# One joint table load in place of a dummy logarithm ahead of the reciprocal square roots

### What does this kernel compute?

```python
def rmsnorm(x, g):
    xf = x.astype(jnp.float32)
    xf = xf * lax.rsqrt(jnp.mean(xf * xf, axis=-1, keepdims=True) + EPS)
    return xf.astype(x.dtype) * g

def first_block(x, ...):
    ...
    for i in range(DEPTH):
        h = rmsnorm(x, norm_g[i, 0]) * (1.0 + scale) + shift
        y = short_conv_mixer(h, ...) if i % 2 == 0 else ssd_mixer(h, ...)
        x = x + gate * rmsnorm(y, norm_g[i, 1])
        ...
        h = rmsnorm(x, norm_g[i, 2]) * (1.0 + scale) + shift
        y = swiglu_ffn(h, f_w_in[i], f_w_out[i])
        x = x + gate * rmsnorm(y, norm_g[i, 3])
    return x

def second_block(x, ...):
    z = rmsnorm_2(x, g_mix) @ w_in
    ...                                    # two gated mixers; one norms each of 4 heads
    x = x + merged @ w_out
    x = x + hier_moe(rmsnorm_2(x, g_ffn), ...)
    x = x + sigmoid(rmsnorm_2(x, g_ple) @ w_pg) * (p @ w_ple)
    return rmsnorm_2(x, g_final)
```

### Which lines change?

The dummy logarithm and the wait ahead of it (`V.settle`, for the last signal of ScalarE's own stream) give way to an explicit load of the set `natural_log_exp_and_others`, which holds the logarithm and the exponential. `rsqrt` and all calls stay.

```diff
             def ln_table():
 
-                V.settle()
-                V.send(A(spare_a[:, :], epsc[:, :], ACT.Ln))
+                act.preload_act_table_set("natural_log_exp_and_others")
 
             def rsqrt(out_, in_, scale, sem):
 
                 V.link(A(out_, in_, ACT.Ln, bias=epsc[:, 0:1], scale=scale))
                 V.send(A(out_, out_, ACT.Exp, scale=-0.5), sem)
```

### What did one profiled run look like?

The page is one execution under the profiler, slowest core; times in us unless marked ns, Lnnn a source line. Parts: engine busy times, 40 slices in busy tenths (PEclk is TensorE's granted clock), DMA queues, the critical chain, the costliest instruction groups (busy, mean ns, idle before and its releaser), DMA issues.

```text
span 2764.5 us, 29856 instructions
## 1 busy us (share of the span) xinstructions
PE 2540.2 (92%) x11718; PEld 1916.5 (69%) x11718; DVE 1610.3 (58%) x1875; ACT 1211.5 (44%) x1279; POOL 117.8 (4%) x180
## 2 busy tenths in 40 slices
PE   3998999998999999789999899899789999999857
PEld 2786788885877776558888688778556666666535
DVE  6777665544667556453223345443378888888643
ACT  1323322224455545342222334442267777777532
POOL 1001000000000000000000100000011100110010
PEclk7999999999999999899999999999889999999979
DMA  7554455532222221112232232122389999999631
GB/s 260 183 183 152 153 175 174 177 110 65 77 61 77 77 77 61 46 61 92 92 106 84 84 96 77 54 76 84 132 301 376 378 374 375 375 376 379 227 118 54
DMA packets 332278, 447.70 MB, mean 162 GB/s; under 512 B 13936, under 2 KB 222732, under 8 KB 332172
## 3 DMA queue, kind: packets, MB, share of 16 engines
q1 hardware_dynamic: 323084, 416.84, 44.5%
q0 software_dynamic: 5344, 18.09, 2.0%
q10 hardware_dynamic: 3744, 11.27, 1.1%
HBM read 429.40 MB, written 16.78 MB: 161 GB/s over the span
## 4 chain that ended last, share of the span: by engine, by line
PE 86%; DVE 6%; issue 3%; ACT 3%; DMA 1%; POOL 0%; SPq 0%; POOLq 0%; DVEq 0%; ACTq 0%
PE pj L1851 19%; PE pj L1853 18%; PE pj L1852 18%; PE M L2051 4%; PE M L2053 4%; PE M L2052 4%; PE M L1841 3%; PE pj L2051 2%; PE pj L2053 2%; PE pj L2052 2%; PE M L1950 1%; DVE acc L1193 1%; DMA raw<-in_ada_w_dram 1%; PE M L2040 1%; ACT L780 1%
## 5 line engine op out<-in xcount | busy, mean ns | idle before, releaser
L1851 PE MATMUL pj<-h_hi,w_hi 128*128 128x512 f32 x1600 | 644.9, 403 | 34.6 <-DVE h_lo L1244 15.1
L1201 DVE TENSOR_TENSOR w_lo<-raw,w_hi 128x1024 fp32r<-128x1024 f32 (+1 forms) x300 | 358.5, 1228 | 501.8 <-ACT w_hi L770 501.1
L1852 PE MATMUL pj<-h_lo,w_hi 128*128 128x512 f32 x1600 | 628.1, 393 | 0.0
L1853 PE MATMUL pj<-h_hi,w_lo 128*128 128x512 f32 x1600 | 628.1, 393 | 0.0
L1493 DVE TENSOR_TENSOR ew_lo<-eraw,ew_hi 128x2048 fp32r<-128x2048 f32 x198 | 451.2, 2295 | 102.2 <-ACT ew_hi L906 102.0
L906 ACT ACTIVATE ew_hi<-eraw 128x2048 fp32r<-128x2048 f32 x198 | 378.8, 1917 | 144.9 <-PE pj L2053 63.5
L770 ACT ACTIVATE w_hi<-raw 128x1024 fp32r<-128x1024 f32 (+1 forms) x300 | 298.2, 1036 | 203.4 <-PE pj L1853 142.2
L1851 PEld LDWEIGHTS pj<-h_hi,w_hi 128*128 128x128 f32 x1600 | 303.9, 190 | 108.2 <-issue 45.8
L1853 PEld LDWEIGHTS pj<-h_hi,w_lo 128*128 128x128 f32 x1600 | 303.3, 190 | 65.8
L1852 PEld LDWEIGHTS pj<-h_lo,w_hi 128*128 128x128 f32 x1600 | 304.1, 190 | 63.1 <-issue 2.2
L2051 PE MATMUL M<-ew_hi,xgT_hi 128*64 128x512 f32 x528 | 211.2, 400 | 11.3 <-DVE xgT_lo L1498 6.4
(11 more groups left out here) (432 smaller groups left out, 3005.9 us busy)
## 6 DMA issues: line engine op xcount, KB each, us to landing
eraw<-in_w_dram SPq DMA_DIRECT2D x198, 1024.0 KB, 8.5
raw<-in_ada_w_dram SPq DMA_DIRECT2D x48, 1024.0 KB, 5.2
raw<-in_f_w_in_dram SPq DMA_DIRECT2D x44, 1024.0 KB, 5.0
raw<-in_w_in_dram SPq DMA_DIRECT2D x20, 1024.0 KB, 5.1
raw<-in_f_w_out_dram SPq DMA_DIRECT2D x16, 1024.0 KB, 5.2
raw<-in_m_w_in_dram SPq DMA_DIRECT2D x16, 1024.0 KB, 5.3
raw<-in_a_w_in_dram SPq DMA_DIRECT2D x12, 1024.0 KB, 5.2
y_rows<-ytok ACTq DMA_DIRECT2D x33, 256.0 KB, 5.6
```

The lines of the kernel that those rows point to most:

```text
L1201: V.send(TN(w_lo[:, q % 4, 0:z - b, :], raw[:, n % 3, b - s0:z - s0, :], w_hi[:, q % 4, 0:z - b, :].bitcast(F32), ALU.subtract), s("lo_rea ...
L1851: mm(o, wh, hi[:, k, :], start=k == 0, stop=False)
L1852: mm(o, wh, lo[:, k, :], start=False, stop=False)
L1853: ins = mm(o, wl, hi[:, k, :], start=False, stop=k == G["nk"] - 1)
```

### What were the times without the change?

| | before |
|---|---|
| median time of 3 runs | 2767.21 us (2766.16 to 2768.5) |
| span of the profiled execution | 2764.5 us |
| PE busy | 2540.2 us (92%) |
| DVE busy | 1610.3 us (58%) |
| ACT busy | 1211.5 us (44%) |
| chain that ended last | PE 86%, DVE 6%, issue 3%, ACT 3%, DMA 1% |

### What happened to the run time?

New time over old: 0.9942, so faster.

| | before | after |
|---|---|---|
| median time | 2767.23 us (4 runs) | 2752.02 us (2748.15 to 2752.69, 4 runs) |
| ratio, 95% interval | | 0.9942 [0.9929, 0.9954] |
| span of the profiled execution | 2764.5 us | 2750.9 us |
| ACT busy | 1211.5 us | 1182.8 us |
| PE busy | 2540.2 us | 2542.3 us |

15.2 us faster; 2752.0 us had been forecast. The profiled execution took 2752.69 us, the longest of its four runs; that of before, by its span, was one of the shortest of its own. So the two spans differ by only 13.6 us.

A forecast was written before the change was run, and what follows sets the result against it. Where the change acts, a serial chain was taken to bound the kernel, not an engine's throughput: 12 x 1.283 = 15.4 us plus 0.2 from 2767.2 gives 2751.6; forecast 2752.0 us, range 2747.0 to 2757.0.

The forecast's parts named there:

- the load between logarithm and exponential: Goes in 20 places; twelve, at eight norms of x and four of y, lie on the last-ending chain: 15.4 us.
- What a load costs: All ScalarE table loads in this kernel take 1283 ns, whichever line asks for them.
- The rival: Automatic placement still loads one set per function: nothing saved, about 0.7 us added per norm of y, near 2770 us; slower: 0.03.
- the dummies: 20 dummy logarithms, almost wholly under waits; on the chain only in first and last norm, some 0.1 us each.
- the eight group norms: The other eight of the 20 loads, in the groups' norms, run under matmuls and should give nothing.
- shorter pauses of TensorE may win a little in the matmuls after them: In the matmuls behind TensorE's pauses: a possible little win, given no size.
- the prediction's example: In the layer ending at 1206 us, loads of both norms, x and y, are on the chain with nothing beside them.
- The experts' weight stream: One load stands before the expert stage, whose weight stream may take it back, up to 1.3 us.

### Why was the prediction right, but for one step?

**The main cause: the load between logarithm and exponential stood on the critical chain twelve times, and the joint set takes it away.** TensorE has nothing to do while a norm of x or y is finished, and the chain that ended last before the change holds all twelve loads, so each load of 1.283 us there was 1.28 us of the kernel. The starts of logarithm and exponential were 2.00 us apart before and are 0.72 us apart after; twelve times 1.283 is 15.4 us, and the medians differ by 15.2 us (2767.23 to 2752.02). With the joint set loaded a second time between the two functions, all else as in the change, the kernel took 2767.49 us against 2766.75 us of before: the load alone brings back the whole gain. That the median met the forecast of 2752.0 us to 0.02 us is luck: the four runs lie between 2748.15 and 2752.69 us, and the clock of TensorE, below, moved single stages by up to 2 us either way.

**What a load costs.** The prediction took 1283 ns from the rows, with nothing added. The Trainium skill's page "ScalarE: Activation LUTs" (section "What ACT_TABLE_LOAD costs") gives the same 1283 ns and adds a drain of about 1380 ns, 2.66 us for each switch of sets; an estimate from that page is 12 x 2.66 = 31.9 us. The trace differs: the distance of the two functions fell by 2.00 - 0.72 = 1.28 us, so the measurement decides for the load alone.

**That the joint set counts as loaded.** The rival was that the automatic placement would go on loading a set for each function, near 2770 us. Its price was a little high: it let the logarithm's load hide in a wait of 0.56 us, but with the dummy gone that wait is 0.77 us, which leaves 0.5 us for each of the four norms of y, near 2769 us. It didn't happen: of 24 loads ahead of the exponential 4 were left, in the four head norms that prepare nothing. The same page (section "Table sets: the hidden batching unit") says that logarithm and exponential need one load with the joint set; the trace agrees, with 20 explicit loads for the 20 pairs. With the set of the logarithm alone named in the same place, all 24 came back and the kernel took 2766.5 us.

**That the dummies were worth next to nothing.** The forecast gave them 0.1 us each in the first and the last norm. With the dummy and its wait put back behind the joint load the kernel took 2751.46 us, against 2752.02 us without: no cost that can be seen. In the last norm, from the load to the first sum, 2736.70 to 2738.86 us before and 2723.83 to 2725.90 us after, it is the 0.1 us (2.16 to 2.07; with the dummy put back 2.17). In the first norm the first square follows 1.29 us behind the start of the load where it was 1.41 us, again 0.1 us; but in the six profiled executions the sixteen products behind it took from 8.63 to 10.07 us, which hides it in the time of the kernel.

**That the eight group norms give nothing.** With the old preparation left in them the kernel took 2749.99 us. In the trace the shift against before is -6.60 us at the exponential of one group norm and -5.34 us at the logarithm of the next: the 1.28 us is won and returned each time, as an idle ScalarE.

**The step that missed: "shorter pauses of TensorE may win a little in the matmuls after them".** In the second layer's norm of x, the prediction's example (its logarithm starts at 1202.97 us before), they lose. The products behind it ran for longer at the lower of TensorE's two levels of granted clock, 0.50 of full speed. Before, by stretch (start and end, length, then the busy time of PE, PEld, DVE, ACT and POOL; the figure behind POOL is the granted clock):

```profile
1208.00:1211.20 3.20, 3.13 (x8) 2.48 (x9) 3.20 (x6) 1.44 (x2) 0.00 (x0) 0.50 0.02 5
1211.20:1225.00 13.80, 13.80 (x62) 11.45 (x61) 10.00 (x13) 9.01 (x10) 0.00 (x0) 0.99 0.24 76
```

After, TensorE's first products and the one where the clock rose:

```profile
1200.75 0.76 PE L1850 MATMUL pj<-h_hi,w_hi 128*128 128x512 f32 x1 [3.86 <-DVE h_lo L1243]
1201.31 0.63 PE L1851 MATMUL pj<-h_lo,w_hi 128*128 128x512 f32 x1
...
1206.01 0.52 PE L1850 MATMUL pj<-h_hi,w_hi 128*128 128x512 f32 x1
1206.36 0.39 PE L1851 MATMUL pj<-h_lo,w_hi 128*128 128x512 f32 x1
```

The pause ahead of the first product had shrunk from 5.14 to 3.86 us, but the products started every 0.43 us until 1206.0 us, 5.3 us long, where before it was 3.1 us; then every 0.23 us. About five products more at the low level cost about 5 x 0.2 = 1.0 us, and the trace lost 1.04 us from this norm to the next (-7.32 to -6.28 us). The loss is the same with the dummy put back (1.01 us) and with the group norms left alone (1.05 us), while the two kernels that have a load between logarithm and exponential again, and with it the pause of 5.14 us, lost 0.24 and 0.25 us.

Two more places go the same way. The products that sum the squares of this norm took 9.89 us for 9.49 us (0.40 us lost; 0.35 and 0.41 us in the other two kernels without that load, nothing in the two with it). From the last exponential to the end of the span 0.64 us were lost (0.69 and 0.66 us against nothing), at a granted clock of 0.56 for 0.70. Over the expert stage, from the exponential ahead of it to the logarithm behind it, the three kernels without the load won 1.73, 1.76 and 0.69 us. So a shorter pause was followed by gains and losses alike; why TensorE stayed longer at the low level behind it is not shown.

**The experts' weight stream.** The forecast allowed it to take back the load ahead of it, up to 1.3 us. It took nothing: the stage's first product starts 9.89 us earlier (2016.42 to 2006.53 us), as the norm ahead of it does. Then 0.6 us went within the first products, on which the chain runs in both traces: twelve of them started 0.43 us apart where nine had, the others 0.23 us, and 3 x 0.2 = 0.6 us; the granted clock of that stretch was 0.68 instead of 0.74. Through the 32 experts the shift stayed at -9.27 us.

### What carries over to other kernels?

Count table loads by where they stand, not by how many there are: twelve on the chain were worth 15.2 us, eight beside them nothing. Where two functions follow each other in a serial stretch, load ahead of it, while the engine waits anyway, one set that holds both, and look in the profile whether the loads in between are gone. A dummy call under a wait is free, and taking it out wins nothing. The same count shows what is left here: in the trace after, two of the four head norms' loads ahead of the exponential still stand on the chain (1746.43 and 1813.62 us), and in the last norm the explicit load itself does (2723.83 us), as nothing is waited for there.

### What did the runs show of the hardware?

A load of the set that is already there takes the full time: 20 second loads of the joint set had 1283 ns each, and cost the kernel 15.5 us (2767.49 against 2752.02), with twelve of them on the chain.

An earlier start can meet TensorE's clock at its other level. At the end of the expert stage the same products, 9.27 us earlier, were granted the full clock where they had 0.65 before. Two stretches of 4 us, by engine, with the granted clock behind the POOL column, first before, then after:

```profile
2596.00:2600.00 4.00, 4.00 (x13) 2.10 (x14) 0.00 (x0) 0.00 (x0) 0.00 (x0) 0.65 0.55 210
2600.00:2604.00 4.00, 4.00 (x21) 2.57 (x19) 0.00 (x0) 0.77 (x1) 0.00 (x0) 0.92 0.00 0
```

```profile
2586.73:2590.73 4.00, 4.00 (x18) 2.34 (x19) 0.00 (x0) 0.00 (x0) 0.00 (x0) 1.00 0.58 220
2590.73:2594.73 4.00, 2.48 (x15) 1.60 (x13) 1.23 (x1) 1.02 (x1) 0.00 (x0) 1.00 0.06 14
```

The shift grew there from -9.27 to -11.24 us, more than a whole load is worth. In single products the granted clock has two levels, 0.43 and 0.23 us from start to start; the Trainium skill's "TensorE: Matmul & The Clock Gate" (section "Part 1: The HAM clock gate") names them as 1.2 and 2.4 GHz, and the trace agrees, with 0.50 and 1.00 of full speed. Losses and gains of 0.4 to 2.0 us from this source stand beside a gain that was the same 1.28 us, to 0.01 us, at each of the twelve norms, and partly offset one another.
